# Block products in three feed-forward stages: seven in place of eight for pairs of gate and up steps

### What is the reference?

```python
def swiglu(x, w_gu, w_down):
    gate, up = jnp.split(x @ w_gu, 2, axis=-1)
    return (jax.nn.silu(gate) * up) @ w_down

x = x + 0.5 * swiglu(rms_norm(x, ffn2_norm[l]), ffn2_w_gu[l], ffn2_w_down[l])
```

### What does the change do?

In the stages `ffn1`, `ffn3` and `ffn4` the steps (3, 4), (6, 7) and (9, 10) are done as 2 x 2 block products: two token blocks by two halves of the inner dimension, times two halves by two steps. Instead of the eight products that this takes, seven are made, of sums of the blocks. The five other steps stay as they were. The four sums of the activations are formed once per stage on VectorE, the four sums of the weights for every pair, also on VectorE, from four tiles that are loaded into buffers of their own (`PB`); the sums are then split like any tile. The products that add up in bank 4 are copied out in between (`snap`), and VectorE adds or subtracts other banks (`c11`, `c22`, `c12`). Work on rope angles, lambda and side loads moves to `ffn2`, and the last side load waits longer.

```diff
+PAIRED = ("ffn1", "ffn3", "ffn4")
+PAIR_STEPS = (3, 6, 9)
...
+    order += [("m1", 3), ("m2", 3), ("m6", 3), ("d", 2), ("m7", 3), ("p5", 3), ("m4", 3), ("p3", 3), ("g0", 5), ("g1", 5), ("d", 3)]
+    order += [("m1", 6), ("m2", 6), ("m6", 6), ("d", 4), ("m7", 6), ("p5", 6), ("d", 5), ("m4", 6), ("p3", 6), ("g0", 8), ("g1", 8), ("d", 6)]
+    order += [("m1", 9), ("m2", 9), ("m6", 9), ("d", 7), ("m7", 9), ("p5", 9), ("m4", 9), ("p3", 9), ("d", 8), ("d", 9), ("d", 10)]
...
-                nc.scalar.activation(WH[:, n % RING, 0:w], RAW[:, n % RING, 0:w], ACT.Copy).then_inc(S["w_hi"], 1)
+                nc.scalar.activation(WH[:, n % RING, 0:w], source(n), ACT.Copy).then_inc(S["w_hi"], 1)
...
+                def x_blocks():
+
+                    act.wait_ge(S["act_ready"], 4 * version[name] + 4)
+                    for half in range(2):
+                        for k in range(4):
+                            last = nc.scalar.activation(AF[:, 2 * half:2 * half + 2, k, :], PS[:, half:4:2, k * P:(k + 1) * P],
+                                                        ACT.Copy, scale=gain(name, 4 * half + k))
+                    last.then_inc(S["x_blocks"], 1)
...
+                def snap(dst, kind, s):
+
+                    act.wait_ge(S["tile_used"], at(kind, s) + 1)
+                    nc.scalar.activation(dst, bank(4), ACT.Copy).then_inc(S["snap"], 1)
...
+                def s_sums():
+
+                    dve.wait_ge(S["x_blocks"], 2 * PAIRED.index(name) + 1)
+                    link(nc.vector.tensor_tensor(AF[:, 3], AF[:, 1], AF[:, 3], ALU.subtract))
+                    link(nc.vector.tensor_tensor(AF[:, 1], AF[:, 0], AF[:, 1], ALU.subtract))
+                    link(nc.vector.tensor_tensor(AF[:, 0], AF[:, 3], AF[:, 0], ALU.subtract))
+                    nc.vector.tensor_tensor(AF[:, 2], AF[:, 2], AF[:, 0], ALU.add).then_inc(S["sums"], 1)
...
+                    nc.vector.tensor_tensor(T8F, PB[0], PB[1], ALU.add).then_inc(S["sums"], 1)
...
+                    nc.vector.tensor_tensor(PB[0], T8F, PB[2], ALU.add).then_inc(S["sums"], 1)
...
+                    nc.vector.tensor_tensor(PB[1], PB[1], PB[2], ALU.add).then_inc(S["sums"], 1)
...
+                    nc.vector.tensor_tensor(PB[3], PB[0], PB[3], ALU.add).then_inc(S["sums"], 1)
...
+                    nc.vector.tensor_tensor(M1F, M1F, bank(5), ALU.add).then_inc(S["sums"], 1)
...
+                    nc.vector.tensor_tensor(U3F, bank(7), U3F, ALU.subtract).then_inc(S["sums"], 1)
...
+                    nc.vector.tensor_tensor(U2F, bank(7), U2F, ALU.subtract).then_inc(S["sums"], 1)
...
+                w_lo(at("m2", 3))
+                w_lo(at("m6", 3))
+                hidden_lo(2)
+                w_lo(at("d", 2))
+                c11(3)
+                t4(3)
+                w_lo(at("m7", 3))
+                hidden(3, 0, M1F[:, CW:], M1F[:, 0:CW])
+                w_lo(at("p5", 3))
+                w_lo(at("m4", 3))
+                w_lo(at("p3", 3))
+                c22(3)
+                w_lo(at("g0", 5))
+                hidden(3, 1, bank(4)[:, CW:], SG[:, 1, :])
+                t1(6)
+                c12(3)
...
+                def product(kind, s, b, a_hi, a_lo, start, stop):
+
+                    n = at(kind, s)
+                    tile_ready(n)
+                    for k in range(4):
+                        c = slice(k * 512, (k + 1) * 512)
+                        last = matmul3_tok(bank(b), a_hi[:, k, :], a_lo[:, k, :], WH[:, n % RING, c], WL[:, n % RING, c],
+                                           start and k == 0, stop and k == 3)
+                    last.then_inc(S["tile_used"], 1)
...
+                def pair_of_steps(s):
+
+                    pe.wait_ge(S["h_raw"], hiddens_to(f, s - 1, 0))
+                    x_product("m1", s, 4, 0, 0, True, False)
+                    pe.wait_ge(S["h_raw"], hiddens_to(f, s - 1, 1))
+                    x_product("m2", s, 5, 0, 1, True, True)
+                    pe.wait_ge(S["snap"], 3 * pair_no(name, s) + 1)
+                    pe.wait_ge(S["sums"], sum_no[name, "s_lo", 0])
+                    s_product("m6", s, 4, False, False)
+                    down_step(s - 1 if s == PAIR_STEPS[0] else s - 2)
+                    pe.wait_ge(S["snap"], 3 * pair_no(name, s) + 2)
+                    s_product("m7", s, 4, False, False)
+                    if s > PAIR_STEPS[0]:
+                        pe.wait_ge(S["sums"], sum_no[name, "c12", s - 3])
+                    s_product("p5", s, 7, True, False)
+                    if s == PAIR_STEPS[1]:
+                        down_step(s - 1)
+                    pe.wait_ge(S["snap"], 3 * pair_no(name, s) + 3)
+                    x_product("m4", s, 4, 1, 1, False, True)
+                    pe.wait_ge(S["sums"], sum_no[name, "c22", s])
+                    s_product("p3", s, 7, False, True)
```

More of the change, by code:

```diff
@@ L52 @@
 pos_loaded att_s att_nm att_e att_p att_t att_pt att_hi att_lo
[L53 to L56, removed]
+lat_sq lat_sum lat_sd lat_f lat_hi lat_ready rope_done rope_ang rope_tab uq_ps kv_ps kv_sb
+uq_evac pool_ps pool_out conv_ps conv_sb conf_in conf_sum conf_mean
+conf_out tap diag_ready lam_exp lam_ready bias_ps bias_row bias_dma q_loaded0 q_loaded1 q_loaded2 q_loaded3 x_blocks sums snap
+bias_ready side_loaded x_scaled qk_ps qk_raw part_in mix_ps mix_sd mix_act mix_normed qk_sq qk_red
 sconv_ready df_s df_in df_nm df_e df_p df_t df_pt df_o df_sq df_ms
@@ L162, in program @@
     CC, n_con = columns(CONSTS)
-    tile0, n_tiles = {}, 0
+    tile0, ends, stored0, unit_of, ring = {}, {}, {}, {}, []
+    n_tiles = n_stored = 0
     for name, n in PHASES:
-        tile0[name] = n_tiles
-        n_tiles += n
+        tile0[name], stored0[name] = n_tiles, n_stored
+        if name.startswith("ffn"):
+            for kind, s in paired_order() if name in PAIRED else plain_order():
+                unit_of[name, kind, s] = n_tiles
+                if kind in ("g0", "g1", "d"):
+                    ring.append((n_tiles, n_stored + stored_at(kind, s)))
+                n_tiles += 1
+        else:
+            ring += [(n_tiles + t, n_stored + t) for t in range(n)]
+            n_tiles += n
+        n_stored += n
+        ends[name] = n_tiles
+    ring_no = {n: r for r, (n, _) in enumerate(ring)}
+    gu_no = {(name, s): k for k, (name, kind, s) in enumerate(key for key in unit_of if key[1] == "g1")}
     version = {name: v for v, name in enumerate(VERSIONS)}
@@ L180, in last_use @@
         if b.startswith("ffn"):
-            return ends[b] - 3 + half
+            return unit_of[b, "p3", STEPS - 2] + 1 if b in PAIRED else unit_of[b, f"g{half}", STEPS - 1] + 1
         if b.startswith("out"):
@@ L225, in program @@
         AR_N = 17 * 1024 - 256
+        S_AT = 4864
+        with nc.sbuf_tensor("arena_head", [P, S_AT], f32), nc.sbuf_tensor("s_hi_part", [P, 4, 4, P], f32r) as SH, \
+                nc.sbuf_tensor("s_lo_part", [P, 4, 4, P], f32r) as SL:
+            pass
         AR = sb("arena", [P, AR_N])
@@ L265, in program @@
         HF = area(2 * SEQ, TB, CW)
+        HFS = [HF, area(4 * SEQ, TB, CW)]
+        M1F, U2F, U3F = (area(6 * SEQ + k * 512, 512) for k in range(3))
+        PB = [area(S_AT + 2 * TILE + k * TILE, TILE) for k in range(4)]
         SQ = area(AR_N - 2 * D, TB, D)
@@ L374, in program @@
         LAMS, LAM2, NLAM = SMALL[:, 104:106], SMALL[:, 106:108], SMALL[:, 108:109]
-        POSI = area(LATE + 4 * SEQ, SEQ).bitcast(i32)
-        ANG, TURN, ANG_S, ANG_C = (area(LATE + 5 * SEQ + k * SEQ, SEQ) for k in range(4))
+        POSI = area(12 * SEQ, SEQ).bitcast(i32)
+        ANG, TURN, ANG_S, ANG_C = (area(13 * SEQ + k * SEQ, SEQ) for k in range(4))
         PI, PI_IN = 3.141592653589793, 3.1415925
@@ L393, in program, with pair_no, gates_to, hiddens_to @@
         MEM_SCALE, MLA_SCALE, DIFF_SCALE = 64 ** -0.5, (P + ROPE) ** -0.5, 32 ** -0.5
+        S_OF = {"m6": 0, "m7": 1, "p3": 2, "p5": 3}
+        q_loaded = [S["q_loaded0"], S["q_loaded1"], S["q_loaded2"], S["q_loaded3"]]
+        sum_no = {(name, *key): len(SUM_ORDER) * k + j + 1 for k, name in enumerate(PAIRED) for j, key in enumerate(SUM_ORDER)}
+        def pair_no(name, s):
+            return len(PAIR_STEPS) * PAIRED.index(name) + PAIR_STEPS.index(s)
+        def gates_to(f, s, tb):
+            return TB * STEPS * f + GATE_ORDER.index((s, tb)) + 1
+        def hiddens_to(f, s, tb):
+            return TB * STEPS * f + HIDDEN_ORDER.index((s, tb)) + 1
+        def pair_source(name, kind, s):
+            if kind == "p5":
+                return T8F
+            return PB[{"m1": 0, "m6": 0, "m7": 1, "p3": 2, "m2": 3, "m4": 3}[kind]]
+        kind_of = {n: key for key, n in unit_of.items()}
+        def source(n):
+            if n in ring_no:
+                return RAW[:, ring_no[n] % RING, 0:width(n)]
+            return pair_source(*kind_of[n])
         MEM_BANK = (1, 2, 1, 1)
@@ L422, in _, with pair_load @@
```

(271 more changed lines are left out.)

203 lines of the change are left out of this document (178 added, 25 removed).

### What does the profiler show before the change?

How to read it: one execution, slowest core, us unless ns; L and a number is a source line. 1 busy time by engine, 2 the same in 40 slices (tenths; PEclk the granted TensorE clock), 3 DMA queues, 4 the chain that set the end, 5 groups by cost and what they waited for, 6 DMA issues and landing times.

```text
span 1325.8 us, 16993 instructions
## 1 busy us (share of the span) xinstructions
PE 1308.9 (99%) x7120; PEld 1099.9 (83%) x7120; DVE 766.9 (58%) x975; ACT 696.6 (53%) x938; POOL 5.6 (0%) x13
## 2 busy tenths in 40 slices
PE   7999999999999999999999999999999999999998
PEld 6888888888988888888787888888888898888887
DVE  5545547877567444465353457655444798755543
ACT  6544448776555444474543367645444757644442
POOL 0000000000000000000000000000000000000000
PEclk9999999999999999999999999999999999999999
DMA  8555545432156555545444531467555334455551
GB/s 341 196 185 172 187 156 191 147 111 96 50 219 252 191 190 191 189 160 192 145 170 154 182 129 65 162 219 270 190 190 190 131 138 145 178 190 185 186 186 60
DMA packets 35004, 228.07 MB, mean 172 GB/s; under 512 B 3884, under 2 KB 6188, under 8 KB 8560
## 3 DMA queue, kind: packets, MB, share of 16 engines
q1 hardware_dynamic: 32784, 218.30, 46.4%
q0 software_dynamic: 1008, 6.04, 1.2%
q10 hardware_dynamic: 1136, 2.66, 0.5%
HBM read 225.92 MB, written 2.11 MB: 172 GB/s over the span
## 4 chain that ended last, share of the span: by engine, by line
PE 95%; ACT 2%; DVE 2%; issue 1%; DMA 0%; SPq 0%; ACTq 0%; DVEq 0%
PE ps L2005 25%; PE ps L2007 25%; PE ps L2006 25%; PE ps L1920 7%; PE ps L2096 2%; PE ps L1931 1%; PE ps L2038 1%; PE ps L2046 1%; PE ps L2051 1%; PE ps L2061 1%; PE ps L400 1%; PE ps L402 1%; PE ps L401 1%; ACT w_hi_part L456 1%; PE ps L1978 1%
## 5 line engine op out<-in xcount | busy, mean ns | idle before, releaser
L1203 DVE TENSOR_TENSOR w_lo_part<-w_raw,w_hi_part 128x2048 fp32r<-128x2048 f32 (+1 forms) x208 | 472.2, 2272 | 372.4 <-ACT w_hi_part L456 372.3
L456 ACT ACTIVATE w_hi_part<-w_raw 128x2048 fp32r<-128x2048 f32 (+1 forms) x207 | 392.8, 1898 | 336.6 <-PE ps L2007 327.9
L2005 PE MATMUL ps<-w_hi_part,x_hi 128*128 128x512 f32 (+1 forms) x1040 | 406.4, 391 | 0.8 <-DVE w_lo_part L1203 0.5
L2007 PE MATMUL ps<-w_hi_part,x_lo 128*128 128x512 f32 (+1 forms) x1040 | 398.7, 383 | 0.0
L2006 PE MATMUL ps<-w_lo_part,x_hi 128*128 128x512 f32 (+1 forms) x1040 | 397.9, 383 | 0.0
L2007 PEld LDWEIGHTS ps<-w_hi_part,x_lo 128*128 128x128 f32 x1040 | 195.4, 188 | 39.1
L2005 PEld LDWEIGHTS ps<-w_hi_part,x_hi 128*128 128x128 f32 x1040 | 195.6, 188 | 36.8 <-DVE w_lo_part L1203 0.7
L2006 PEld LDWEIGHTS ps<-w_lo_part,x_hi 128*128 128x128 f32 x1040 | 195.8, 188 | 35.9
L2005 PE MATMUL ps<-w_hi_part,h_hi_part 128*128 128x512 f32 x464 | 185.6, 400 | 0.0
L2007 PE MATMUL ps<-w_hi_part,h_lo_part 128*128 128x512 f32 x464 | 181.3, 391 | 0.0
L2006 PE MATMUL ps<-w_lo_part,h_hi_part 128*128 128x512 f32 x464 | 180.6, 389 | 0.0
(11 more groups left out here) (396 smaller groups left out, 1022.7 us busy)
## 6 DMA issues: line engine op xcount, KB each, us to landing
w_raw<-in_tiles SPq DMA_DIRECT2D x203, 1024.0 KB, 4.8
w_raw<-in_tiles SPq DMA_DIRECT2D x3, 512.0 KB, 6.0
arena<-in_w_ukv POOLq DMA_DIRECT2D x1, 1536.0 KB, 11.9
arena<-in_w_dkv POOLq DMA_DIRECT2D x1, 1280.0 KB, 6.4
w_raw<-in_tiles SPq DMA_DIRECT2D x2, 536.0 KB, 3.9
x_res<-in_x SPq DMA_DIRECT2D x4, 256.0 KB, 5.2
arena<-in_mem ACTq DMA_DIRECT2D x1, 1024.0 KB, 5.1
bias_rows<-bias_line POOLq DMA_DIRECT2D x1, 1024.0 KB, 8.5
```

The lines of the kernel that those rows point to most:

```text
L456: nc.scalar.activation(WH[:, n % RING, 0:w], RAW[:, n % RING, 0:w], ACT.Copy).then_inc(S["w_hi"], 1)
L1203: nc.vector.tensor_tensor(WL[:, n % RING, 0:w], RAW[:, n % RING, 0:w], WH[:, n % RING, 0:w], ALU.subtract).then_inc(S["w_split"], 1)
L2005: nc.tensor.matmul(o, a_hi, w_hi, start=start, stop=False, skip_group_check=True)
L2007: return nc.tensor.matmul(o, a_lo, w_hi, start=False, stop=stop, skip_group_check=True)
```

### What were the times without the change?

| | before |
|---|---|
| time, median of 3 runs | 1329.26 us (1327.36 to 1332.72) |
| span of the profiled execution | 1325.8 us |
| TensorE busy | 1308.9 us (99%) |
| VectorE busy | 766.9 us (58%) |
| ScalarE busy | 696.6 us (53%) |
| GpSimd busy | 5.6 us |
| moved from and to HBM | 172 GB/s over the span |

### What was predicted before the run?

TensorE was taken to bound the changed stages, with VectorE about as loaded over a pair and its plain tiles. 1329.3 - 24.5 (matmuls removed) + 10 (waits for VectorE) = about 1315 us, range 1304 to 1328.

### Faster or slower?

Run time went down by 1.5%.

The changed kernel takes 1309.93 us (median of four runs, 1306.76 to 1310.53), the kernel before 1330.59 us beside it. The ratio is 0.9845, with a 95% interval of 0.9823 to 0.9866: 20.7 us are gained. The profiled executions have spans of 1325.8 and 1307.6 us. Executions of one kernel lie some 4 us apart with a fall of the granted clock (its mean is 0.997 in three of the four of the changed kernel, 0.999 in the one of 1306.76 us), which in the trace lies ahead of the changed stages, so the experiments are read by the lengths of these stages.

The account below looks back on a forecast made before the run.

Parts of the forecast that it names:

- The bound and the gain: In the changed stages TensorE is the bound; twelve matmuls fewer in each of nine pairs save 2.72 us each, 24.5 us.
- The moved side work: Rope angles, lambda and small loads move into a stage with slack; counted as nothing.
- The waits for VectorE: In the pairs, TensorE waits for VectorE 1 to 1.5 us per pair, about 10 us in all.
- as much to do as TensorE: Over a pair and its three plain tiles, VectorE has 41.0 us of work against TensorE's 40.8.
- one sum between two splits: In the products, split high plus low take 4.2 of 5.44 us, so one sum between them makes TensorE wait.
- A product's slot: In the ring of three split tiles, a product's slot comes free 5.44 us before it is wanted.
- Work that the prediction put inside a pair: During seven products and one down tile (TensorE 24.5 us), VectorE has about 26.4 us, including eight splits and two sums.
- the prediction's sum without its waits: Whole kernel: 1329.3 less the 24.5 us of matmuls left out, before 10 us of waits are added.

### Why the time fell, and where the prediction was right and wrong

The kernel went from 1330.59 to 1309.93 us. The main cause is that TensorE sets the end in the three paired stages and has 108 matmuls fewer there. Putting twelve of them back in each of the nine pairs, with everything else left as it was, made these stages 25.2 us longer and took the kernel from 1309.93 to 1334.17 us, a little above the kernel before.

**The bound and the gain: right.** The prediction took the matmuls left out as time on the path, 24.5 us, and most of this came: each paired stage lost 6.8 to 7.0 us of the 8.16 that its 36 matmuls were priced at, and TensorE stayed busy without a listed wait for a split.

**The moved side work: right.** It was counted as nothing. The stretch that received it took 277.14 us before and 277.18 after, and the stage from which nothing was moved away gained as much as the two others.

**The waits for VectorE: wrong.** The step that failed is that VectorE would have as much to do as TensorE (41.0 against 40.8 us over a pair and the plain tiles behind it, those of steps that stayed as they were), that one sum between two splits would make TensorE wait, and that 1 to 1.5 us a pair, 10 us in all, would be lost. The trace shows no such wait. Three things were off in it.

- The load was too high. VectorE is busy for 37.61 of the 42.66 us of the first pair with its plain tiles, and for 43.24 of the 48.10 us of the second. Each 2048-wide operation was counted at its duration of 2.27 us, but in a row they start 2.20 us apart; the first of these stretches holds three weight sums and the start of a fourth, not four; and TensorE's turns of the hidden blocks were left out of its side. The Trainium skill, "VectorE: DVE Perf Modes", section on the TRN2 errata, states (N + 151)/0.96 ns for a float32 addition of two tensors with N elements, which is 2291 ns for 2048. The trace agrees, with 2.28 to 2.29 us for the length of one operation; the step from one to the next is the shorter 2.20 us.
- A product's slot does not always come free 5.44 us ahead. Beside a down tile it is 2.72 + 5.44 = 8.16 us: the slot of the product `m7` is free when `m2` has been used, and `m6` and a down tile lie between. In the first pair a sum stands right ahead of the split of `m7`, and this split still ends 1.1 us before TensorE wants it.
- Work that the prediction put inside a pair was done ahead of it: in the first two pairs of the stage the splits of the first two products end before the pair begins, among the plain tiles, which each take TensorE 5.44 us and not 2.72.

The direction of that worry was sound and its size was not. With one more VectorE operation of 2.28 us for each pair, ahead of its first weight sum, the paired stages grew by 4.86 us together, and with the same operation ahead of the split of `m7`, among the products, by 9.56 us, with TensorE listed as waiting for splits there (7.5 us in nine waits). The kernel stands 1.1 to 1.7 us a pair short of such waits, not past them.

**A term that was not foreseen.** The 24.5 us took 0.227 us for every matmul. The four products of a pair that read the activation sums go at 0.2333. When they read plain activations instead, with all other work the same, the pace was 0.2267 and the three stages were 3.31 us shorter. The three stages gained 20.56 us; of the 24.5 - 20.56 = 3.9 us that they fell short, 3.3 go with this pace, 0.6 were not followed up, and none is a listed wait for a split. That 1315 us came as near as it did is in part luck: the prediction's sum without its waits gives 1304.8 us, and a loss of 3.9 us that it did not have stood in the place of the 10 that did not come.

### What carries over to other kernels?

An engine's load against the bound's is the first half of the question; the second is how far ahead of use each of its results is ready, and this is read at each tile, as the end of the producer against the start of the consumer. Where slots are freed by steps of unequal length, put the extra work beside the long step: here the sums beside a down tile and among plain tiles left TensorE no listed wait. The room there is small: one more operation of the same length beside the down tile cost half its time. A block scheme that trades products for sums pays only while the products' engine sets the end, and one more operation on the engine that makes the sums shows how near the change of bound is.

### What did the runs show of the hardware?

Matmuls of equal shape went at two paces in one kernel at full granted clock: 0.2267 us with the activations as stationary operand, 0.2333 with the sums of activations, which lie in another tensor; the loads of the stationary operand took 188 ns in both. The work of the neighbouring engines was not the cause: with it unchanged, and the plain activations read in place of the sums, the pace came back to 0.2267. The Trainium skill, "SBUF — State Buffer", section on the two separate sides, states that the SBUF ports of TensorE, of ScalarE and the pair that VectorE has to itself never wait on anyone. The run agrees as far as it goes (0.2267 us beside a VectorE that did the same work). Why the second tensor is slower stays open; the run that read the plain activations also read one set of blocks four times, and other values.

In the profiled execution of the changed kernel the granted clock fell in the mixer, far from the change (stretch, its us, then busy us and instruction count of each engine, granted clock, DMA share, GB/s):

```profile
324.00:326.00 2.00, 2.00 (x20) 2.00 (x20) 0.78 (x4) 1.99 (x8) 0.00 (x0) 1.00 0.00 0
326.00:334.00 8.00, 7.94 (x132) 7.23 (x131) 4.06 (x7) 3.16 (x11) 0.00 (x0) 0.57 0.16 51
```

TensorE was busy in the 2 us before the fall, at the clock's upper level (2.4 GHz), and the 8 us that follow average 0.57, mostly its lower level (1.2 GHz). The trace of before and those of three of the four experiments stay at 1.00 there. `ffn1` starts at 388.80 us with the fall, 2.33 us later than in the trace of before (386.47); in the three experiments without it, which have the changed kernel's code up to there, it starts at 386.02 to 386.65. The lengths of the paired stages do not contain this. Nor is the fall peculiar to the change: of ten executions of the kernel before, six with a mean granted clock of 0.999 or more took 1327.0 to 1328.0 us, and four with 0.996 or 0.997 took 1330.7 to 1332.4 us.
